# A two-block transformer kernel: the order of steps as a layer begins, one modulation group and the rotary angles moved

## What was changed

In layer 1 the modulation group that opened the layer is taken from there and put between the last four steps of the inverse, so that the inverse holds five groups in layer 1 and four in layer 0 (as before). In its old place layer 1 prepares the first three chunks of the qkv projection ahead. In layer 0 the three turns of the rotary angles move from among the steps of the qkv projection to the steps of `z` behind it; since their old scratch (`K.y`) is in use there, they work in `K.lat`, and the positions are loaded into the later place of the sine table in place of `K.posi`, which is in use by then.

```diff
 def order1(L):
     ahead = lambda key, n: ("ahead", (lambda K: K.jobs1[L], key, n))
     if L:
-        yield ("ada0", 1)
+        yield ahead("qkv", 2)
     first = lambda turn: [turn] if L == 0 else []
-    yield from [("norm1", None), ("qkv", 2), ("small", 1), ("qkv", 1), ("small", 2), *first(("angles", 1)), ("qkv", 1), ("small", 1), *first(("angles", 1)),
-                ("qkv", 1), *first(("angles", 1)),
-                ("qkv", 1), ("small", 1), *first(("conditions", None)), ("qk", 1), ("qkv", 1), ahead("z", 1), ("small", None), ("qk", None), ("qkv", 1), ahead("z", 3),
-                ("qkv", None), ("z", 2), ahead("z", 5), ("gdn", 1), ahead("z", 7)]
+    yield from [("norm1", None), ("qkv", 2), ("small", 1), ("qkv", 1), ("small", 2), ("qkv", 1), ("small", 1), ("qkv", 1), ("qkv", 1), ("small", 1), *first(("conditions", None)), ("qk", 1), ("qkv", 1), ahead("z", 1), ("small", None), ("qk", None), ("qkv", 1), ahead("z", 3),
+                ("qkv", None), ("z", 1), *first(("angles", 1)), ("z", 1), *first(("angles", 1)), ahead("z", 5), ("gdn", 1), *first(("angles", 1)), ahead("z", 7)]
...
                 ("gdn", 1), ("gate_s", 1), ("ada0", 2), ("gdn", 4), ahead("gate_s", 6), ("ada0", 1), ("gdn", 4), ahead("gate_s", 7),
-                ("gdn", 4), ("ada0", 1)]
+                ("gdn", 2), *([("ada0", 1)] if L else []), ("gdn", 2), ("ada0", 1)]
     yield from [("gate_s", 1), ("gdn", 1), ("xbc", 1)]
...
-            self.act(tab, K.y[:, 2, :] if name == "cos" else K.y[:, 4, :], ACT.Sin).then_inc(*self.up("misc_s", name))
+            self.act(tab, K.lat[:, 2, :] if name == "cos" else K.lat[:, 4, :], ACT.Sin).then_inc(*self.up("misc_s", name))
...
-        ang, pos = K.y[:, 0, :], K.y[:, 3, :]
+        ang, pos = K.lat[:, 0, :], K.lat[:, 3, :]
         self.wait_ge(K.sem("inputs"), 48)
-        self.e.tensor_copy(pos, K.posi).then_inc(*up("misc_v"))
+        self.e.tensor_copy(pos, K.sin.bitcast(I32)).then_inc(*up("misc_v"))
...
-                for to, name in ((K.posi, "pos"), (K.cvec, "c"), (K.v2, "v2")):
+                for to, name in ((K.sin.bitcast(I32), "pos"), (K.cvec, "c"), (K.v2, "v2")):
```

More of the change, by code:

```diff
@@ L2483, in angles @@
         K, up, mine = self.K, self.up, self.mine
-        ang, pos = K.y[:, 0, :], K.y[:, 3, :]
+        ang, pos = K.lat[:, 0, :], K.lat[:, 3, :]
         self.wait_ge(K.sem("inputs"), 48)
-        self.e.tensor_copy(pos, K.posi).then_inc(*up("misc_v"))
+        self.e.tensor_copy(pos, K.sin.bitcast(I32)).then_inc(*up("misc_v"))
         self.wait_ge(*mine("misc_v"))
         self.ts(ang, pos, K.V1[0]["inv"], None, ALU.mult).then_inc(*up("misc_v"))
-        for name, shift, kk, r in (("cos", 0.25, K.y[:, 1, :], K.y[:, 2, :]), ("sin", 0.0, K.y[:, 5, :], K.y[:, 4, :])):
+        for name, shift, kk, r in (("cos", 0.25, K.lat[:, 1, :], K.lat[:, 2, :]), ("sin", 0.0, K.lat[:, 5, :], K.lat[:, 4, :])):
             self.wait_ge(*mine("misc_v"))
```

## The computation

```python
def first_block(x, positions, ...):
    cos, sin = rope_tables(positions)          # positions * inv, then cos and sin
    for l in range(DEPTH):                     # DEPTH = 2
        x = hybrid_layer(x, cos, sin, ...)
    return rmsnorm(x, final_norm_g)

def hybrid_layer(x, cos, sin, ...):
    xn = rmsnorm(x, norm1_g)
    proj = xn @ w_in                           # qkv, small columns, z, gates, xbc, ...
    ...
    y_ssd = ssd_mixer(ssd_z, ssd_xbc, ssd_dt, ...)
    y_mla = mla_mixer(mla_cq, mla_ckv, mla_kr, cos, sin, ...)
    y_gdn = gdn_mixer(gdn_qkv, gdn_z, ...)     # chunks of 64, with a triangular solve
    ...
    h = x + mixed @ w_out
    f = jnp.square(jax.nn.relu(rmsnorm(h, norm2_g) @ w_up)) @ w_down
    return h + f

def ada_mod(cvec, w, b):                       # second block: w is 1024 x 6144 in each layer
    return jnp.split(jax.nn.silu(cvec) @ w + b, 6, axis=-1)
```

## Where the time went without the edit

| | |
|---|---|
| median time of 3 runs | 2462.86 us |
| profiled execution: time, span | 2460.65 us, 2458.9 us |
| TensorE busy | 2379.9 us (97%) |
| VectorE busy | 1431.5 us (58%) |
| ScalarE busy | 1249.3 us (51%) |
| GpSimd busy | 279.9 us (11%) |
| DMA, mean over the span | 155 GB/s |
| one weight unit (1 MB), issue to landing, median | 4.8 us |

### One profiled run, no edit

One profiled execution on the slowest core, in us unless ns is written; L12 is line 12 of the kernel. 1 busy time (PEld: TensorE's weight loads), 2 busy tenths in 40 slices (PEclk: granted clock), 3 DMA queues, 4 the chain that ended last, 5 costly groups with the idle time before them and its releaser, 6 DMA issues.

```text
span 2458.9 us, 48140 instructions
## 1 busy us (share of the span) xinstructions
PE 2379.9 (97%) x21314; PEld 2203.0 (90%) x21314; DVE 1431.5 (58%) x2147; ACT 1249.3 (51%) x1845; POOL 279.9 (11%) x163
## 2 busy tenths in 40 slices
PE   8989999999999899999999999999999999998999
PEld 8979898999999798899999886887789998787999
DVE  6764875765477467766655247643335554676554
ACT  6746556554476465466543367532223453445543
POOL 4203000000041210001000004200000001331000
PEclk9999999999999999999999999999999999999999
DMA  5344354555444444445553245333225542223555
GB/s 201 138 160 167 138 177 168 187 189 189 165 169 142 154 156 153 172 159 202 189 186 123 103 137 207 111 117 149 104 94 182 205 158 88 88 85 138 182 188 179
DMA packets 56128, 381.00 MB, mean 155 GB/s; under 512 B 6256, under 2 KB 9840, under 8 KB 10736
## 3 DMA queue, kind: packets, MB, share of 16 engines
q1 hardware_dynamic: 55024, 374.59, 42.9%
q10 hardware_dynamic: 896, 3.33, 0.5%
HBM read 375.80 MB, written 1.05 MB: 153 GB/s over the span
## 4 chain that ended last, share of the span: by engine, by line
PE 73%; DVE 13%; ACT 7%; DMA 4%; issue 2%; POOL 0%; SPq 0%; DVEq 0%; ACTq 0%; POOLq 0%
PE ps L954 19%; PE ps L956 19%; PE ps L955 19%; DVE r L2260 4%; ACT r L1591 3%; DMA ring<-in_win 2%; PE ps L1035 1%; PE ps L1036 1%; PE ps L1037 1%; PE ps L913 1%; PE ps L1093 1%; PE ps L875 1%; PE ps L992 1%; DMA ring<-in_hin 1%; PE ps L993 1%
## 5 line engine op out<-in xcount | busy, mean ns | idle before, releaser
L954 PE MATMUL ps<-r,r 128*128 128x256 f32 (+1 forms) x4448 | 1320.4, 297 | 14.1 <-POOL r L3161 4.4
L955 PE MATMUL ps<-r,r 128*128 128x256 f32 (+1 forms) x4448 | 1305.6, 294 | 0.0
L956 PE MATMUL ps<-r,r 128*128 128x256 f32 (+1 forms) x4448 | 1304.8, 293 | 0.0
L2260 DVE TENSOR_TENSOR r<-ring,r 128x1024 fp32r<-128x1024 f32 (+1 forms) x562 | 682.8, 1248 | 514.7 <-ACT r L1591 514.2
L954 PEld LDWEIGHTS ps<-r,r 128*128 128x128 f32 x4448 | 836.9, 188 | 52.1 <-issue 12.4
L956 PEld LDWEIGHTS ps<-r,r 128*128 128x128 f32 x4448 | 836.7, 188 | 24.9
L955 PEld LDWEIGHTS ps<-r,r 128*128 128x128 f32 x4448 | 837.1, 188 | 24.3 <-issue 0.5
L1591 ACT ACTIVATE r<-ring 128x1024 fp32r<-128x1024 f32 (+1 forms) x610 | 610.8, 1042 | 277.2 <-DMA ring<-in_fo 65.4
L3208 POOL TENSOR_TENSOR slab<-slab 128x512 f32<-128x512 f32 (+1 forms) x20 | 28.7, 1433 | 1226.1 <-ACT slab L1707 1205.7
L3161 POOL TENSOR_TENSOR r<-ring,r 128x1024 fp32r<-128x1024 f32 x48 | 113.6, 2395 | 243.2 <-ACT r L1591 243.1
L2346 DVE SCALAR_TENSOR_TENSOR slab<-ps,v,slab 128x255 f32<-128x255 f32 (+1 forms) x168 | 67.8, 475 | 81.7 <-ACT slab L1659 81.7
(11 more groups left out here) (357 smaller groups left out, 2534.7 us busy)
## 6 DMA issues: line engine op xcount, KB each, us to landing
ring<-in_win SPq DMA_DIRECT2D x73, 1024.0 KB, 4.8
ring<-in_ada SPq DMA_DIRECT2D x48, 1024.0 KB, 4.8
ring<-in_fi SPq DMA_DIRECT2D x44, 1024.0 KB, 4.8
ring<-in_fo SPq DMA_DIRECT2D x36, 1024.0 KB, 4.7
ring<-in_wup SPq DMA_DIRECT2D x32, 1024.0 KB, 4.7
ring<-in_wdn SPq DMA_DIRECT2D x32, 1024.0 KB, 4.8
ring<-in_hin SPq DMA_DIRECT2D x20, 1024.0 KB, 4.8
ring<-in_nqkv SPq DMA_DIRECT2D x12, 1024.0 KB, 4.7
```

The lines of the kernel that those rows point to most:

```text
L954: self.mm(o, hi[:, k - k0, cs], xh, k == 0, False)
L955: self.mm(o, hi[:, k - k0, cs], xl, False, False)
L956: i = self.mm(o, lo[:, k - k0, cs], xh, False, k == last)
L2260: self.tt(K.low(p), K.raw(p), K.high(p).bitcast(F32), ALU.subtract).then_inc(*self.up("w_lo_v", p))
```

## Timing with the edit

About level: a run takes 0.35% more time than it did.

The changed kernel takes 2470.7 us (median of 5 runs, 2469.18 to 2473.88) against 2462.86 us: ratio 1.0035, 95% interval 1.0021 to 1.0049. It is slower by about 8 us, 0.2 us above the range that was given.

The account below looks back on a forecast made before the run. TensorE, busy for 97% of the span, was taken to bound the kernel, so only its idle stretches count. Terms -3, +5.5 and -0.5 us sum to +2 us on 2462.86: 2464.8 us expected, between 2457.5 and 2470.5.

Parts of the forecast that it names:

- Layer 1 begins 3 us sooner: Start of layer 1: projection unit issued one unit earlier wins about 2.5 us; third chunk costs 0.5, returns 1; net -3 us.
- The inverse loses 5.5 us: Inverse of layer 1: gate load starting only at 812.9 us costs TensorE 5.2 us, one more row addition 0.4; together +5.5 us.
- The angles win 0.5 us: Layer 0: angles leaving VectorE's queue ahead of the convolution's taps win some 1.5 us, may cost 1 us later; net -0.5 us.
- The 1 us: Layer 0: possible cost of the 6 us of angles, moved to where VectorE is less pressed.

## Review

### Why the prediction was wrong

The forecast was 2 us more; the change is slower by 7.8 us. It makes TensorE stand at two new places, and wins less than that where layer 1 begins and at the convolution. The larger loss is in the inverse of layer 1: with the third modulation group moved one step into the inverse, and nothing else altered, the kernel with the two moves of layer 1 goes from 2467.74 to 2459.79 us, 7.95 us less. The other is in layer 0: the rotary angles in the steps of z, alone, take 2463.17 to 2468.36 us, 5.2 us more.

**Layer 1 begins 3 us sooner: right.** The forecast was that without the modulation unit the first projection's weights arrive a unit earlier and the add to x no longer stands behind two subtractions. The add now starts as TensorE ends the tile, and the matmuls gain 3.8 us over that stretch in all three kernels that have this part. Some of it can be the clock: TensorE was granted 0.86 from 650 to 662 us before, and 1.00 from 658 to 668 us after. With the inverse mended the kernel is 3.4 us faster than before.

**The inverse loses 5.5 us: the mechanism was right, the size too small.** The forecast was that a third modulation unit ahead of the gate's second half in the three-unit ring delays its load until TensorE has run that group, and that ScalarE, waiting for it in order, holds the inverse. So it is: the group ended at 816.84 us, the load was issued at 816.92, ScalarE waited 6.48 us, TensorE 7.94 us where it had waited 1.70. Over the whole inverse the matmuls lost 8.2 us in the changed kernel and 9.6 us in the one with only the moves of layer 1. Two terms were short. The load took 5.8 us to land (issue 816.92, copy 822.70) and not 4.8. And the added group has its price: with the load in time, the inverse of that trace was still 1.2 us longer, about the length of the group's matmuls (1.33 us), where only 0.4 us had been put down for a row addition. With the group moved up, TensorE's waits between 785 and 845 us came down from 16.6 to 7.6 us. The mean granted clock of the 12 runs also rose, from 0.9883 to 0.9905; what part of the 7.95 us is the clock's was not separated.

**The angles win 0.5 us: this step failed.** The forecast had them win 1.5 us at the convolution and cost 1 us in z, where VectorE was thought less pressed; measured, they cost 5.2 us. The win at the convolution is there: the wait of 2.2 us went and one of 1.0 us came, and the matmuls gain 1.1 us. The 1 us had no row behind it and left three things out.

First, VectorE's idle time (2.1 and 1.1 us) lay before subtractions that waited for ScalarE, and not ahead of the copy out of PSUM that TensorE waits for: the angles' 6 us put that copy at 91.50 us where it had been at 85.65, and TensorE waited 1.8 us for the bank.

Second, ScalarE's part was left out of the sum. Among the qkv steps both Sin calls follow a Silu and the trace shows no table load before either. In z the second Sin comes between two Exp calls of the inverse, and needs a load of 1.28 us before it, with another before the next Exp: these are the two instructions that ScalarE has more. The copies of z's next chunks stand behind it, and their subtraction started at 97.60 us and not at 90.03; 1.7 us of that delay are the load and the Sin, and by the other 5.85 us the step of VectorE that ScalarE's Exp waits for was late already. The Trainium skill, "ScalarE: Activation LUTs", section "What ACT_TABLE_LOAD costs", gives 1283 ns for the load and about 2.66 us for a switch with a drain. The trace agrees on the load (1.28 us) and not on the drain: Sin started 1.29 us after its load began, and the load 0.02 us after the instruction before it ended.

Third, the clock fell at the stop. In the kernel with the angles alone, TensorE waited 3.5 us until 109.6 us and was granted 0.66 of its clock from 106 to 116 us (a part of it at 1.2 GHz and not 2.4), and did 39 matmuls in the time of 89. With both Sin calls put behind the inverse this wait was 1.5 us, the clock stayed at 1.00 there, and the kernel took 2464.15 us: 4.2 of the 5.2 us were gone. The mean granted clock of 12 runs of each kernel, 0.9887 and 0.9905, leaves room for all of this to be the clock's (0.0018 of 2465 us is 4.4 us, an estimate of the most it can be). That a stop brings the fall with it is not shown: at the first stop, of 1.8 us, the clock fell in the trace of the whole change (0.83 from 86 to 96 us) and in neither of the other two (1.00).

How the 5.2 us divide between VectorE and ScalarE stays open. With the Sin calls out of z the median is 1.0 us above the kernel before, with an interval (0.9990 to 1.0013) that holds no change; yet in the trace TensorE still waits 4.5 us in z, 5.8 with them. The Sin calls were not moved with VectorE's angles left in their old place.

By these runs the sum is -3.4 + 7.95 + 5.2 = +9.8 us; the whole change measured +7.8, with an interval from about 5.2 to 12.1 us (0.21% and 0.49% of 2463), so the parts add up within it. The forecast had -3 + 5.5 - 0.5. The step that put the result outside the range is the angles: with layer 1's moves alone the kernel took 2467.74 us, inside the forecast range of 2457.5 to 2470.5.

### What to carry to other kernels

Moving a unit in a ring of weights moves the load of every unit behind it: count, for each place where an engine prepares ahead, which unit must be used before that load can start, and whether that use comes earlier in the program than the preparation. Before work is moved to an engine with idle time, see what its next instruction there releases, and what stands on the other engines' queues with it. On ScalarE look at the functions on either side of the new place: a Sin that cost 0.4 us behind a Silu cost two table loads of 1.28 us more between two Exp calls.

### What the runs showed of the hardware

- A 1 MB weight unit, the only one in flight from 816.9 us, took 5.8 us from issue to the copy that waited for it, and 6.3 us at the same place with only layer 1's moves; the median of all loads of that matrix is 4.8 us.
- In the steps of z, the traces with stops of 1.8 and 3.5 us (angles alone) and of 1.8 and 2.2 us (the whole change) both show a granted clock of 0.66 over the 10 us at the second stop; the trace with 1.8 and 1.5 us shows 1.00. Over the 10 us at the first stop, 1.8 us in all three, the whole change shows 0.83 and the other two 1.00. One trace of each.
- A Sin directly behind a Silu (44.78 us in the kernel before) ran without a table load; a Sin behind an Exp (96.20 us in the kernel after) came behind a load of 1.28 us, and so did the next Exp.
